# Eight spare raw slabs, an earlier bias load, and ScalarE shares in the values' bias and the norm

## The chip, the cores and the metric

The kernel runs on 8 cores of one Trainium2 chip. Each core computes 128 of the 1024 rows; no core waits for another. The metric is the device time of the slowest core in microseconds.

## The reference

One layer of a streaming encoder, with an input projection, two groups of attention heads, an output projection and a norm.

```python
proj = x @ w_in + b_in
qa, ka, va, ga, qb, kb, vb, gb, qi, ki, wi = jnp.split(proj, SPLIT_IDX, axis=-1)
ya = chunk_relpos_attention(qa, ka, va, rel_bias)          # 8 heads, a band of 640 keys
yb = indexed_sparse_attention(rope(qb), rope(kb), vb, rope(qi), rope(ki), wi, topk)   # 8 heads, one key head, 256 picked keys
y = jnp.concatenate([ya * jax.nn.silu(ga), yb * jax.nn.silu(gb)], axis=-1) @ w_out
ple = jax.nn.sigmoid(x @ w_pg + b_pg) * (p_i @ w_ple)
return layer_norm(ALPHA * x + y + ple, ln_g, ln_b)
```

`x` is 1024 x 2048, `w_in` 2048 x 6728, and all is float32.

## The kernel before

Weights come from HBM as 172 slabs of 128 x 1024 after a first stage; SyncE issues the loads in order. ScalarE casts each slab to a high part, VectorE (GpSimd for keys and values before block QB1) subtracts it from the raw slab for the low part, and TensorE takes three products of the parts for each piece of 128 columns. All engines walk one schedule: the blocks of slabs in a fixed order (`BLOCKS`), with the stages of attention between them. A raw slab's buffer comes free when its low part is made. From block QB1 on, the last of group B's projections, six spare buffers lie in `x_home`, the space of the activations; they are free when the last value block (V7) is done. Biased blocks are evicted by VectorE with a bias row in one shared buffer that GpSimd loads, and QB's rows are rotated by GpSimd.

Of the kernel before, what the change touches and what calls it, by code (L numbers as in the profile page):

```python
# [66 lines left out]

SLAB = 1024

RAW, SPLIT, SPARE, LEAD = 5, 4, 6, 3  # L70
FIRST_ITEMS = 2 * KT
DEEP = 3
SUBS = 4
# [34 lines left out]

ROW_SLAB = FIRST_SLAB["K3"]
RAW_SLOT, RAW_PREVIOUS, _users = [], [], {}
for _n in range(N_SLABS):
    _slots = list(range(RAW)) + ([RAW, RAW + 1] if _n < ROW_SLAB else [])
    if _n >= LATE_SLAB:
        _slots += range(RAW + 2, RAW + 2 + SPARE)
    _slot = min(_slots, key=lambda i: (_users.get(i, LATE_SLAB - 1 if i >= RAW + 2 else i - RAW - 2), i))
    RAW_SLOT.append(_slot)
    RAW_PREVIOUS.append(_users.get(_slot))
    _users[_slot] = _n  # L120
# [34 lines left out]
def make_schedule():  # L155

    order, start = [], {}
    for b in BLOCKS:
        start[b] = len(order)
        order += [("mm", b, s, j) for s, j in steps_of(b)]  # L160
    after = {n: [] for n in range(-1, len(order) + 16)}

    def put(n, *stage):
        after[min(n, len(order) - 1)].append(stage)

    end = {b: start[b] + len(steps_of(b)) - 1 for b in BLOCKS}

    stages = [(-1, ("first_evac",)), (-1, ("ki_rope",))]
    k0, q0, g0, k1, v1 = (start[b] for b in ("K0", "QA0", "GA0", "K1", "V1"))
    stages += [(k0 + 3, ("ki_turn", 0)), (k0 + 4, ("ki_turn", 1)), (k0 + 5, ("kb_rope",)), (k0 + 7, ("masks",))]  # L170
    dots = [q0 + 5, q0 + 7, g0 + 1, g0 + 3, g0 + 5, g0 + 7, k1 + 1, k1 + 3]
    stages += [(n, ("dots", h)) for h, n in enumerate(dots)]
    for b in BLOCKS:
        what, n = kind(b), number(b)
        if what == "K":
            stages.append((end[b], ("k_evac", n)))
        elif what == "V":

            spare = k1 + 1 if n == 0 else end[b]
            stages += [(end[b], ("v_evac", n)), (spare + 2 - (n == H_A - 1), ("v_turn", n, 0)), (spare + 3 + (0 < n < H_A - 1), ("v_turn", n, 1))]  # L180
            first, late = (k1 + 4, 0) if n == 0 else (start[b] + 1, 1)
            stages += [(first, ("scores", n)), (first + 1, ("least", n)), (first + 2, ("exp", n)), (first + 3, ("norm", n)), (first + 4, ("scale", n)),
                       (first + 4, ("turn", n, 0)), (first + 5 + late, ("turn", n, 1))]
            at = v1 + 3 if n == 0 else end[b] + 6
            stages += [(at, ("pv", n)), (at + 1, ("pv_sum", n))]
        else:
            if what != "PLE":
                stages.append((end[b] + (b == "OB2"), ("evac", b)))
            if what[0] == "G":
                stages += [(end[b] + 3, ("sigmoid", b)), (end[b] + 5, ("gate", b))]  # L190
            if what == "PG":
                stages += [(end[b] + 1, ("sigmoid", b)), (end[f"PLE{n}"] + 2, ("gate", b))]
            if what[0] == "Q":

                stages.append((start["V7"] + 4 if b == "QB0" else end[b] + (7 if b == "QB1" else 4), ("block_turn", b)))
    heavy = [start[b] + i for b in BLOCKS if kind(b) in "KV" and number(b) >= 2 for i in range(8)]
    heavy = [n for i, n in enumerate(heavy) if i % 4 != 3][:2 * ROUNDS]
    assert len(heavy) == 2 * ROUNDS
    for i, n in enumerate(heavy):
        stages.append((n, ("pick", i // 2, i % 2)))  # L200
    stages.append((heavy[-1] + 2, ("pick_mask",)))
    e = end["V7"]
    v7 = start["V7"]
    stages += [(v7 + 3, ("kb_turn", 0)), (v7 + 6, ("kb_turn", 1)), (e + 1, ("b_split", "v")), (start["PG3"], ("b_split", "y"))]
    for i in range(H_B):
        at = e + 3 + B_PERIOD[0] * i // B_PERIOD[1]

        sooner = 1 if i == H_B - 1 else 0
        stages += [(at + n - sooner * (what in ("y_hi", "y_lo")) - (i == 0 and what == "scale"), (what, H_A + i)) for what, n in B_STAGES.items()]
        stages += [(at + n - (i == 0 and r), ("turn", H_A + i, r)) for r, n in enumerate(B_TURNS)]  # L210
    assert at + B_STAGES["pv"] <= end["OA3"]
    for n, stage in sorted(stages, key=lambda s: s[0]):
        put(n, *stage)
    out = [("first", k) for k in range(KT)] + after[-1]
    for n, step in enumerate(order):
        out.append(step)
        out += after[n]
    return out + [("layer_norm",)]
# [91 lines left out]
def build_program(nc, shapes):  # L310
# [61 lines left out]


    first_ps = lambda half, a, b: banks[:, 4 * half:4 * half + 4, a:b]
    B_AT = {"k": 0, "v": SEQ, "y": 2 * SEQ, "q": 3 * SEQ, "slabs": 4 * SEQ}
    hi_flat, lo_flat = (t[:].rearrange("p s c -> p (s c)") for t in (hi, lo))
    past = lambda x, k, a, b: x[:, k * PAST + a:k * PAST + b]
    own = lambda x, k: x[:, OWN + k * P:OWN + (k + 1) * P]
# [25 lines left out]
    b_hi, b_lo, yb_hi, yb_lo = sem("b_hi"), sem("b_lo"), sem("yb_hi"), sem("yb_lo")  # L404
    dve_steps, root_in, root_ok, row_out = sem("dve_steps"), sem("root_in"), sem("root_ok"), sem("row_out")
    pool_steps, last_half = sem("pool_steps"), sem("last_half")
    row_pieces = [slice(j * COL, (j + 1) * COL) for j in range(3)] + [slice(3 * COL, 3 * COL + HALF), slice(3 * COL + HALF, D_MODEL)]
    b_parts = [s[1] for s in ORDER_OF["b_split"]]

# [15 lines left out]
    def raw_of(n):  # L425
# [2 lines left out]
            return raw[:, slot, :]  # L428
        if slot < RAW + 2:
            return row[:, (slot - RAW) * SLAB:(slot - RAW + 1) * SLAB]  # L430
        slot -= 2
        at = (slot - RAW) % 2 * X_COLS + B_AT["slabs"] + (slot - RAW) // 2 * SLAB
        return x_home[:, at:at + SLAB]

    def slab_parts(n):
# [90 lines left out]
        return kb if head >= H_A and head % 2 else prob  # L526

    def y_parts(k):
        at = slice(B_AT["y"] + k * P, B_AT["y"] + (k + 1) * P)
        return x_hi[:, at], x_lo[:, at]  # L530

    def score_cols(head):

# [24 lines left out]
    with es, nc.Block() as block:  # L558

        @block.sync  # L560
        def _(sp):
            def slab(n):
                if RAW_PREVIOUS[n] is not None:
                    wait_lo(sp, RAW_PREVIOUS[n])
                elif RAW_SLOT[n] >= RAW + 2:
                    sp.wait_ge(proj_done, DONE_AT["V7"])
                if n == 1:
# [19 lines left out]
        def _(pool):  # L587
# [32 lines left out]
            for step in SCHEDULE:  # L620
# [9 lines left out]
                    late_constants()  # L630
                if step[0] == "evac" and kind(step[1]) == "QB":

                    pool.wait_ge(bank_read, DONE_AT[step[1]])
                    rotate_own(nc.gpsimd, ch, HEAD_DIM // 2, D_IDX // 2).then_inc(row_ready, 1)
                if step[0] != "mm":
                    continue
                b, s = step[1], step[2:]
                if s == (3, 0) and b in BIASED[1:]:
                    bias_load(b)
                if b == "K3" and s == (1, 0):  # L640
                    for n in range(ROW_SLAB):
# [5 lines left out]
                if b == "OB0" and s == (2, 0):  # L647
# [1 line left out]
                    pool.wait_ge(b_lo, b_parts.index("v") + 1)  # L649
                    pool.wait_ge(turned, turn_no("turn", H_A + H_B - 1, 1) + 1)  # L650
                    pool.dma_start(ln_g, io["ln_g"].partition_broadcast(P)).then_inc(ln_in, 16)
                    pool.wait_ge(pick_mask_ok, 1)
                    pool.wait_ge(low_ok, H_A)
                    pool.dma_start(ln_b, io["ln_b"].partition_broadcast(P)).then_inc(ln_in, 16)

        @block.tensor
# [205 lines left out]
        def _(act):  # L862
# [24 lines left out]
            for step in SCHEDULE:  # L887
# [50 lines left out]
                elif what == "k_evac":  # L938
# [5 lines left out]
                    b0, b1 = (bank[i] for i in BANK_OF[f"K{h}"])  # L944
                    nc.scalar.activation(k_hi[:, 0:3 * P], b0[:, 0:3 * P], ACT.Identity, bias=bc)
                    nc.scalar.activation(k_hi[:, 3 * P:BAND], b1[:, 0:2 * P], ACT.Identity, bias=bc).then_inc(k_hi_ok, 1)
                elif what == "v_turn":
                    _, h, r = step

# [58 lines left out]
                elif what == "layer_norm":  # L1008
                    act.wait_ge(root_in, 1)
                    nc.scalar.activation(dev[:, 1:2], dev[:, 0:1], ACT.Sqrt).then_inc(root_ok, 1)  # L1010

        @block.vector
        def _(dve):
# [155 lines left out]
            for step in SCHEDULE:  # L1169
# [96 lines left out]
                elif what == "v_evac":  # L1266
# [7 lines left out]
                    bc = bias_cols[:, H_A + h:H_A + h + 1]  # L1274
                    b0, b1 = (bank[i] for i in BANK_OF[f"V{h}"])
                    nc.vector.tensor_scalar(v_t[:, 0:3 * P], b0[:, 0:3 * P], bc, None, ALU.add).then_inc(bank_read, 1)
                    nc.vector.tensor_scalar(v_t[:, 3 * P:BAND], b1[:, 0:2 * P], bc, None, ALU.add).then_inc(bank_read, 1)
                elif what == "v_turn":
                    _, h, r = step
                    tiles = turned_tiles(h, r)  # L1280
# [23 lines left out]
                elif what == "layer_norm":  # L1304
# [2 lines left out]
                    ch.link(nc.vector.bn_aggr(mean_var[:], stats[:]))  # L1307
                    nc.vector.tensor_scalar(dev[:, 0:1], mean_var[:, 1:2], LN_EPS, None, ALU.add).then_inc(root_in, 1)
                    dve.wait_ge(ln_in, 32)

                    def centred(j):
                        at = bass.ts(j, COL)
                        ch.step(nc.vector.scalar_tensor_tensor(row[:, at], row[:, at], mean_var[:, 0:1], ln_g[:, at], ALU.subtract, ALU.mult))  # L1313


                    centred(0)
                    dve.wait_ge(root_ok, 1)
                    ch.link(nc.vector.reciprocal(dev[:, 2:3], dev[:, 1:2]))
                    for at in row_pieces:
                        if at.start and at.start % COL == 0:  # L1320
                            centred(at.start // COL)
                        ch.wait()
                        nc.vector.scalar_tensor_tensor(row[:, at], row[:, at], dev[:, 2:3], ln_b[:, at], ALU.mult, ALU.add).then_inc(row_out, 1)  # L1323


def rotary_frequencies():
# [64 lines left out]
```

## Time and profile before

| | before |
|---|---|
| median of 3 runs | 579.99 us (577.4 to 580.88) |
| the profiled execution | 580.21 us, its span 578.4 us (core 2, the slowest) |
| spans of cores 0 to 7 | 578.3, 572.2, 578.4, 572.5, 573.0, 573.8, 576.5, 575.1 us |
| PE, PEld busy | 556.2 us (96%), 509.7 us (88%) |
| DVE, ACT, POOL busy | 425.5 us (74%), 281.1 us (49%), 108.5 us (19%) |
| DMA | 111.75 MB, mean 193 GB/s |
| shares of the chain that ended last | PE 81%, DVE 7%, DMA 6% |

A busy PE is TensorE with products in its pipeline, whose ends are modelled. PEld is its loading of weights. DVE is VectorE, ACT ScalarE, POOL GpSimd, SP SyncE. A wait names the instruction that came last of those waited for. The time of an execution is a little above the longest span.

### The profile page before, as it was taken

What the parts mean: (1) busy time and instruction counts of PE and PEld (TensorE: products, weight loads), DVE (VectorE), ACT (ScalarE), POOL (GpSimd) and SP (SyncE); (2) the same over time, 40 slices, a digit from 0 to 9 for tenths busy, and PEclk for the clock granted to TensorE, in tenths of its full rate; (3) what the DMA queues carried; (4) which work ended last, traced back from release to release, by engine and by line L of the source; (5) the groups of instructions that cost most, each with busy time, mean ns of one, the idle gap of its engine ahead of it and who ended that gap; (6) DMA issues with size and microseconds to landing.
All of it is one profiled execution on the core that took longest, in us unless ns stands there. A gap on an engine that the chain in (4) does not pass through costs nothing.

```text
span 578.4 us, 8643 instructions; the slowest of 8 cores (572.2 to 578.4 us)
## 1 busy us (share of the span) xinstructions
PE 556.2 (96%) x3340; PEld 509.7 (88%) x3340; DVE 425.5 (74%) x633; ACT 281.1 (49%) x410; POOL 108.5 (19%) x80
## 2 busy tenths in 40 slices
PE   7999999999999999999999999999999799999993
PEld 5999999778999989989989989989988688888882
DVE  3778674995326687676788678677478879989997
ACT  4654323676422262362362262352366668786770
POOL 2000710005332025015007015019003100000000
PEclk9999999999999999999999999999999989999998
DMA  8978893999113158267268257265279999987961
GB/s 203 273 213 223 250 165 108 286 295 288 58 62 101 37 158 240 104 172 219 74 181 242 78 146 246 74 167 162 63 195 330 286 333 310 284 256 259 274 237 73
DMA packets 32585, 111.75 MB, mean 193 GB/s; under 512 B 3888, under 2 KB 6336, under 8 KB 32160
## 3 DMA queue, kind: packets, MB, share of 16 engines
q1 hardware_dynamic: 30240, 102.32, 59.9%
q0 software_dynamic: 2304, 8.88, 6.1%
q8 instruction: 26, 0.43, 0.3%
q14 instruction: 15, 0.12, 0.1%
HBM read 110.13 MB, written 1.05 MB: 192 GB/s over the span
## 4 chain that ended last, share of the span: by engine, by line
PE 81%; DVE 7%; DMA 6%; POOL 2%; issue 2%; ACT 1%; SPq 1%; DVEq 0%; ACTq 0%
PE banks L662 74%; PE banks L776 3%; PE banks L857 3%; DMA x_home<-in_w_slabs 2%; DVE slab_lo L1030 2%; DMA raw<-in_x_t 1%; DMA raw<-in_w_slabs 1%; DMA bias_row<-in_b_rows 1%; PE banks L858 1%; SPq L577 1%; PE banks L821 1%; ACT slab_hi L877 1%; PE banks L822 1%; DVE row L1323 0%; DVE row L1313 0%
## 5 line engine op out<-in xcount | busy, mean ns | idle before, releaser
L877 ACT CAST slab_hi<-raw 128x1024 fp32r<-128x1024 f32 (+2 forms) x135 | 127.2, 954 | 75.4 <-PE banks L662 49.5
L1030 DVE TENSOR_TENSOR slab_lo<-raw,slab_hi 128x1024 fp32r<-128x1024 f32 (+2 forms) x107 | 113.5, 1077 | 22.2 <-ACT slab_hi L877 13.4
L662 PE MATMUL banks<-slab_hi,x_hi 128*128 128x512 f32 (+3 forms) x330 | 124.6, 377 | 2.8 <-DVE x_lo L1025 1.7
L662 PE MATMUL banks<-x_hi,slab_hi 128*128 128x384 f32 (+1 forms) x512 | 121.0, 312 | 0.8 <-POOL slab_lo L625 0.7
L662 PE MATMUL banks<-slab_hi,x_lo 128*128 128x512 f32 (+3 forms) x330 | 121.4, 368 | 0.0
L662 PE MATMUL banks<-slab_lo,x_hi 128*128 128x512 f32 (+3 forms) x330 | 121.0, 367 | 0.0
L662 PE MATMUL banks<-x_hi,slab_lo 128*128 128x384 f32 (+1 forms) x512 | 119.2, 309 | 0.0
L662 PE MATMUL banks<-x_lo,slab_hi 128*128 128x384 f32 (+1 forms) x512 | 119.2, 309 | 0.0
L625 POOL TENSOR_TENSOR slab_lo<-raw,slab_hi 128x1024 fp32r<-128x1024 f32 x28 | 67.9, 2444 | 245.9 <-ACT slab_hi L877 245.9
L662 PEld LDWEIGHTS banks<-x_hi,slab_hi 128*128 128x128 f32 x512 | 79.8, 188 | 2.1 <-POOL slab_lo L625 1.3
L662 PEld LDWEIGHTS banks<-x_hi,slab_lo 128*128 128x128 f32 x512 | 79.3, 188 | 0.0
L662 PEld LDWEIGHTS banks<-x_lo,slab_hi 128*128 128x128 f32 x512 | 79.3, 188 | 0.0
L662 PEld LDWEIGHTS banks<-slab_hi,x_hi 128*128 128x128 f32 x330 | 62.0, 188 | 12.0 <-DVE x_lo L1025 2.0
L662 PEld LDWEIGHTS banks<-slab_hi,x_lo 128*128 128x128 f32 x330 | 62.0, 188 | 9.9
L662 PEld LDWEIGHTS banks<-slab_lo,x_hi 128*128 128x128 f32 x330 | 62.2, 188 | 8.2
L1030 DVE TENSOR_TENSOR slab_lo<-x_home,slab_hi 128x1024 fp32r<-128x1024 f32 x32 | 38.5, 1219 | 5.1 <-ACT slab_hi L877 5.0
L883 ACT CAST prob_t<-banks 128x512 fp32r<-128x512 f32 (+1 forms) x34 | 17.4, 511 | 50.5 <-PE banks L776 50.5
L1223 DVE MAX8 best<-score 128x8 f32<-128x1024 f32 x32 | 39.1, 1223 | 1.3 <-DVE block_row L1124 0.2
L1218 DVE MATCH_REPLACE8 score<-best,score 128x1024 f32<-128x1024 f32 x32 | 38.7, 1209 | 0.0
L1036 DVE TENSOR_TENSOR prob_t<-banks,prob_t 128x512 fp32r<-128x512 f32 (+1 forms) x34 | 20.1, 592 | 25.2 <-ACT prob_t L883 25.2
L877 ACT CAST slab_hi<-x_home 128x1024 fp32r<-128x1024 f32 x32 | 33.3, 1051 | 9.2 <-DMA x_home<-in_w_slabs 4.7
L968 ACT ACTIVATE y_prob<-banks,low 128x640 f32<-128x640 f32 (+1 forms) x12 | 10.8, 903 | 35.1 <-DVE low L1152 35.1
(200 smaller groups left out, 722.8 us busy)
## 6 DMA issues: line engine op xcount, KB each, us to landing
raw<-in_w_slabs SPq DMA_DIRECT2D x119, 512.0 KB, 6.5
x_home<-in_w_slabs SPq DMA_DIRECT2D x40, 512.0 KB, 8.3
row<-in_w_slabs SPq DMA_DIRECT2D x13, 512.0 KB, 7.0
raw<-in_x_t SPq DMA_DIRECT2D x11, 512.0 KB, 5.9
bias_row<-in_b_rows POOLq DMA_DIRECT2D x13, 256.0 KB, 6.9
row<-in_x_t SPq DMA_DIRECT2D x4, 512.0 KB, 6.7
raw<-in_w_first SPq DMA_DIRECT2D x12, 164.0 KB, 4.7
toeplitz<-in_toep POOLq DMA_DIRECT2D x8, 128.0 KB, 5.8
```

Of the source, the lines that this page charges most:

```text
L577: sp.dma_start(raw_of(n)[:, 0:w], src).then_inc(raw_in[RAW_SLOT[n]], 16)
L625: nc.gpsimd.tensor_tensor(l, raw_of(done)[:, at], f(h), ALU.subtract).then_inc(pool_lo_ok, 1)
L662: last = nc.tensor.matmul(o, ll if p == 2 else lh, rl if p == 1 else rh, start=first and p == 0 and opens, stop=final and p == 2 and closes)
L776: last = nc.tensor.transpose(o, t, i)
L857: nc.tensor.matmul(two(pv_ps[:, 0:2 * P]), vh, pt[:, i, :, :], start=i == 0, stop=False)
L877: last = nc.scalar.copy(h, raw_of(n)[:, at])
L883: last = nc.scalar.copy(dst, src)
L968: nc.scalar.activation(prob_of(h)[:, 0:tiles_of(h) * P], s_ps[:, score_cols(h)], ACT.Exp, bias=low[:], scale=-1.0, accum_out=total[:]).the ...
L1030: last = nc.vector.tensor_tensor(l, raw_of(n)[:, at], f(h), ALU.subtract)
L1036: last = nc.vector.tensor_tensor(dst, src, f(h), ALU.subtract)
L1218: nc.vector.match_replace(out=score[:], in_to_replace=best[:], in_values=score[:], imm_value=TAKEN).then_inc(picked, 1)
L1223: nc.vector.max(best[:], score[:]).then_inc(picked, 1)
```

## The change

Two spare buffers more, now eight: two in the masks' tile (free after the pick of keys, and after the last band mask), four in the space of eight activation tiles that the first half of V7 has read, and two that are free after V7 as before. The places of B's queries, values and products in `x_hi` and `x_lo` move accordingly. GpSimd issues the bias load of GB1 before it rotates QB1, not in GB1's fourth slab. ScalarE evicts the second part of each value block, and VectorE waits for it before it counts the bank as read. In the norm, ScalarE computes (x - mean) / std of three quarters of the row in four pieces, and VectorE multiplies and adds; the first quarter stays as it was. Two turnings of the indexer's keys and the second turning of the first values come one or two steps later.

```diff
-RAW, SPLIT, SPARE, LEAD = 5, 4, 6, 3
+RAW, SPLIT, SPARE, LEAD = 5, 4, 8, 3
...
+MASK_SLOTS, HALF_SLOTS = (RAW + 2, RAW + 3), tuple(range(RAW + 4, RAW + 8))
+SPARE_AFTER = (0, 1) + (2,) * 4 + (3,) * 2
...
-        _slots += range(RAW + 2, RAW + 2 + SPARE)
-    _slot = min(_slots, key=lambda i: (_users.get(i, LATE_SLAB - 1 if i >= RAW + 2 else i - RAW - 2), i))
+        _slots += [i for i in range(RAW + 2, RAW + 2 + SPARE) if i not in MASK_SLOTS or _n < FIRST_SLAB["OB0"]]
+    _slot = min(_slots, key=lambda i: (_users.get(i, LATE_SLAB + SPARE_AFTER[i - RAW - 2] if i >= RAW + 2 else i - RAW - 2), i))
...
-    stages += [(k0 + 3, ("ki_turn", 0)), (k0 + 4, ("ki_turn", 1)), (k0 + 5, ("kb_rope",)), (k0 + 7, ("masks",))]
+    stages += [(k0 + 4, ("ki_turn", 0)), (k0 + 6, ("ki_turn", 1)), (k0 + 5, ("kb_rope",)), (k0 + 7, ("masks",))]
...
-            stages += [(end[b], ("v_evac", n)), (spare + 2 - (n == H_A - 1), ("v_turn", n, 0)), (spare + 3 + (0 < n < H_A - 1), ("v_turn", n, 1))]
+            stages += [(end[b], ("v_evac", n)), (spare + 2 - (n == H_A - 1), ("v_turn", n, 0)), (spare + 3 + (n < H_A - 1), ("v_turn", n, 1))]
...
-    B_AT = {"k": 0, "v": SEQ, "y": 2 * SEQ, "q": 3 * SEQ, "slabs": 4 * SEQ}
+    B_AT = {"k": 0, "q": SEQ, "half_slabs": 2 * SEQ, "v": 4 * SEQ, "y": 5 * SEQ, "slabs": 6 * SEQ}
...
                 if RAW_PREVIOUS[n] is not None:
                     wait_lo(sp, RAW_PREVIOUS[n])
+                elif RAW_SLOT[n] == MASK_SLOTS[0]:
+                    sp.wait_ge(pick_mask_ok, 1)
+                elif RAW_SLOT[n] == MASK_SLOTS[1]:
+                    sp.wait_ge(low_ok, H_A)
+                elif RAW_SLOT[n] in HALF_SLOTS:
+                    x_half_free(sp)
                 elif RAW_SLOT[n] >= RAW + 2:
                     sp.wait_ge(proj_done, DONE_AT["V7"])
...
                 if step[0] == "evac" and kind(step[1]) == "QB":
+                    if step[1] == "QB1":
+                        bias_load("GB1")
                     pool.wait_ge(bank_read, DONE_AT[step[1]])
                     rotate_own(nc.gpsimd, ch, HEAD_DIM // 2, D_IDX // 2).then_inc(row_ready, 1)
...
-                if s == (3, 0) and b in BIASED[1:]:
+                if s == (3, 0) and b in BIASED[1:] and b != "GB1":
                     bias_load(b)
...
+                elif what == "v_evac":
+                    h = step[1]
+                    if h:
+                        act.wait_ge(turned, turn_no("turn", h, 1) + 1)
+                    else:
+                        act.wait_ge(kb_roped, 1)
+                    act.wait_ge(proj_done, DONE_AT[f"V{h}"])
+                    nc.scalar.activation(v_t[:, 3 * P:BAND], bank[BANK_OF[f"V{h}"][1]][:, 0:2 * P], ACT.Identity,
+                                         bias=bias_cols[:, H_A + h:H_A + h + 1]).then_inc(v_part, 1)
...
                 elif what == "layer_norm":
                     act.wait_ge(root_in, 1)
                     nc.scalar.activation(dev[:, 1:2], dev[:, 0:1], ACT.Sqrt).then_inc(root_ok, 1)
+                    act.wait_ge(shift_ok, 1)
+                    act.wait_ge(bank_read, DONE_AT["OB3"])
+                    for at in row_pieces[1:]:
+                        nc.scalar.activation(row[:, at], row[:, at], ACT.Identity, bias=dev[:, 3:4], scale=dev[:, 2:3]).then_inc(centred, 1)
...
-                    nc.vector.tensor_scalar(v_t[:, 3 * P:BAND], b1[:, 0:2 * P], bc, None, ALU.add).then_inc(bank_read, 1)
+                    dve.wait_ge(bank_read, DONE_AT[f"V{h}"] - 1)
+                    dve.wait_ge(v_part, h + 1)
+                    dve.sem_inc(bank_read, 1)
...
-                    centred(0)
+                    at = row_pieces[0]
+                    ch.step(nc.vector.scalar_tensor_tensor(row[:, at], row[:, at], mean_var[:, 0:1], ln_g[:, at], ALU.subtract, ALU.mult))
                     dve.wait_ge(root_ok, 1)
                     ch.link(nc.vector.reciprocal(dev[:, 2:3], dev[:, 1:2]))
-                    for at in row_pieces:
-                        if at.start and at.start % COL == 0:
-                            centred(at.start // COL)
-                        ch.wait()
-                        nc.vector.scalar_tensor_tensor(row[:, at], row[:, at], dev[:, 2:3], ln_b[:, at], ALU.mult, ALU.add).then_inc(row_out, 1)
+                    nc.vector.tensor_scalar(dev[:, 3:4], mean_var[:, 0:1], dev[:, 2:3], -1.0, ALU.mult, ALU.mult).then_inc(shift_ok, 1)
+                    nc.vector.scalar_tensor_tensor(row[:, at], row[:, at], dev[:, 2:3], ln_b[:, at], ALU.mult, ALU.add).then_inc(row_out, 1)
+                    for j, at in enumerate(row_pieces[1:]):
+                        dve.wait_ge(centred, j + 1)
+                        ch.link(nc.vector.tensor_tensor(row[:, at], row[:, at], ln_g[:, at], ALU.mult))
+                        nc.vector.tensor_tensor(row[:, at], row[:, at], ln_b[:, at], ALU.add).then_inc(row_out, 1)
```

## Rows read from the trace of the kernel before

**Rows 1.** Waits of TensorE, core 2: us in total, times, longest us.

```profile
PE banks L854 <- DVE prob_t L1036: 4.1, 2, 3.8
...
PE banks L776 <- DVE v_lo L1036: 0.9, 1, 0.9
```

**Rows 2.** Chain of waits, core 2: start us, us, what.

```profile
442.61 1.65 POOL block_row L542
...
449.81 5.73 DMA bias_row<-in_b_rows
...
571.51 0.67 DVE row L1313
```

**Rows 3.** Stretches; busy of PE, PEld, DVE, ACT, POOL; clock; DMA share; GB/s.

```profile
415.00:420.00 5.00, 5.00 (x38) 5.00 (x37) 1.45 (x3) 1.78 (x4) 0.00 (x0) 1.00 0.00 0
...
460.00:465.00 5.00, 2.07 (x13) 2.07 (x14) 4.67 (x8) 3.97 (x6) 0.54 (x1) 0.87 1.01 362
465.00:470.00 5.00, 5.00 (x24) 4.28 (x24) 3.10 (x5) 1.93 (x4) 0.00 (x0) 0.79 1.00 341
```

More of the change, by code:

```diff
@@ L406, in build_program @@
     pool_steps, last_half = sem("pool_steps"), sem("last_half")
+    shift_ok, centred = sem("shift_ok"), sem("centred")
+    v_part = sem("v_part")
     row_pieces = [slice(j * COL, (j + 1) * COL) for j in range(3)] + [slice(3 * COL, 3 * COL + HALF), slice(3 * COL + HALF, D_MODEL)]
@@ L430, in raw_of @@
             return row[:, (slot - RAW) * SLAB:(slot - RAW + 1) * SLAB]
-        slot -= 2
-        at = (slot - RAW) % 2 * X_COLS + B_AT["slabs"] + (slot - RAW) // 2 * SLAB
+        if slot in MASK_SLOTS:
+            at = (slot - MASK_SLOTS[0]) * SLAB
+            return late[:, at:at + SLAB]
+        first, at = (HALF_SLOTS[0], "half_slabs") if slot in HALF_SLOTS else (HALF_SLOTS[-1] + 1, "slabs")
+        at = (slot - first) % 2 * X_COLS + B_AT[at] + (slot - first) // 2 * SLAB
         return x_home[:, at:at + SLAB]
@@ L528, in y_parts @@
     def y_parts(k):
-        at = slice(B_AT["y"] + k * P, B_AT["y"] + (k + 1) * P)
-        return x_hi[:, at], x_lo[:, at]
+        at = B_AT["y"] + k * P if k < H_A else B_AT["q"] + (k - H_A) * P
+        return x_hi[:, at:at + P], x_lo[:, at:at + P]
     def score_cols(head):
@@ L651, in _ @@
                     pool.dma_start(ln_g, io["ln_g"].partition_broadcast(P)).then_inc(ln_in, 16)
-                    pool.wait_ge(pick_mask_ok, 1)
-                    pool.wait_ge(low_ok, H_A)
+                    for slot in MASK_SLOTS:
+                        wait_lo(pool, max(n for n in range(N_SLABS) if RAW_SLOT[n] == slot))
                     pool.dma_start(ln_b, io["ln_b"].partition_broadcast(P)).then_inc(ln_in, 16)
@@ L1309, in _ @@
                     dve.wait_ge(ln_in, 32)
-                    def centred(j):
-                        at = bass.ts(j, COL)
-                        ch.step(nc.vector.scalar_tensor_tensor(row[:, at], row[:, at], mean_var[:, 0:1], ln_g[:, at], ALU.subtract, ALU.mult))
-                    centred(0)
+                    at = row_pieces[0]
+                    ch.step(nc.vector.scalar_tensor_tensor(row[:, at], row[:, at], mean_var[:, 0:1], ln_g[:, at], ALU.subtract, ALU.mult))
                     dve.wait_ge(root_ok, 1)
                     ch.link(nc.vector.reciprocal(dev[:, 2:3], dev[:, 1:2]))
-                    for at in row_pieces:
-                        if at.start and at.start % COL == 0:
-                            centred(at.start // COL)
-                        ch.wait()
-                        nc.vector.scalar_tensor_tensor(row[:, at], row[:, at], dev[:, 2:3], ln_b[:, at], ALU.mult, ALU.add).then_inc(row_out, 1)
+                    nc.vector.tensor_scalar(dev[:, 3:4], mean_var[:, 0:1], dev[:, 2:3], -1.0, ALU.mult, ALU.mult).then_inc(shift_ok, 1)
[4 more added lines that the diff above has]
+                        nc.vector.tensor_tensor(row[:, at], row[:, at], ln_b[:, at], ALU.add).then_inc(row_out, 1)
 def rotary_frequencies():
```

## The prediction

> Where the change acts, TensorE sets the pace: late in the kernel it works without a pause except for waits that end on VectorE. The largest is 3.8 us, once, before a product with the values (L854) [rows 1]. The chain of waits goes back from it over VectorE to the load of gate's bias row, issued at 449.81 us, after GpSimd's rotation, which begins at 442.61 us [rows 2]. VectorE works in order, so everything behind the biased eviction stands still until that row has landed. Issued ahead of the rotation, the load starts some 7 us sooner, which is more than the wait. After the pause the granted clock is 0.87 and then 0.79 in two stretches of 5 us, a loss of (0.13 + 0.21) x 5 = 1.7 us, which should go with it [rows 3].
>
> The spare slabs fill a hole: from 415 to 420 us DMA moves nothing, and from 460 us its share is 1.0 [rows 3]. Nearly all slab waits there are hidden behind products, so I price this at 0.3 us beyond the bias. The later turning of values and the shared eviction take about half of the 0.9 us wait at L776 [rows 1]; the shared eviction is otherwise off the path. In the norm VectorE keeps two passes for each piece, now without its scalar operand, against 0.67 us for the first pass of a piece [rows 2]; I give it 0.4 us.
>
> Sum: 3.8 + 1.7 + 0.3 + 0.4 + 0.4 = 6.6 us. It counts on the slowest cores only: spans run from 572.2 to 578.4 us, and the quick core has little of the wait.
>
> The strongest way to slower: ScalarE, in order, now waits for the end of each of the eight value products before it may cast on, and if a cast of about 1 us is exposed each time, 8 us come back and the time is 581.4 us.
>
> I predict 573.4 us, 569.8 to 577.2, with chances of 0.60 for faster by over 1%, 0.37 for within 1%, and 0.03 for slower.

## The result and the profile after

The change took the kernel from a median of 577.75 us (577.27 to 580.88, 6 runs) to 574.33 us (572.99 to 574.96, 6 runs). The ratio of the runs is 0.9915, with an interval of 0.9896 to 0.9934: 4.9 us of 577.75, or 0.85%. By the medians it is 3.4 us. The kernel before was run 19 times more beside the experiments, with a median of 577.90 us (574.68 to 578.85); against these the change gains 3.6 us. It is faster beyond its uncertainty, and within 1%. All medians and ratios leave out runs in a slower state, in which the cores of a die show a lower clock: two of the kernel before (639.70 and 643.31 us), one with the bias and the slabs (596.51 us) and one with the shared eviction alone (643.93 us).

The page of the kernel after, core 0, the slowest: span, busy time, and the granted clock in 40 slices.

```profile
span 573.0 us, 8665 instructions; the slowest of 8 cores (568.9 to 573.0 us)
...
PE 554.2 (97%) x3340; PEld 508.7 (89%) x3340; DVE 421.0 (73%) x627; ACT 286.1 (50%) x422; POOL 107.6 (19%) x80
...
PEclk9999999999999999999999999999999999999997
```

Between the two pages VectorE gave up 4.5 us of busy time and ScalarE took on 5.0 us. Core 2, the slowest before at 578.4 us, now has a span of 570.8 us. Its waits of TensorE, which answer to [rows 1] (us in total, times, longest us):

```profile
PE banks L679 <- DVE x_lo L1055: 3.2, 1, 3.2
PE banks L798 <- DVE ident L1045: 1.2, 1, 1.2
PE banks L679 <- DVE slab_lo L1060: 1.1, 1, 1.1
PE banks L838 <- DVE score L1241: 0.3, 1, 0.3
PE banks L793 <- DVEq L1309: 0.3, 1, 0.3
PE banks L679 <- DVE score L1241: 0.2, 1, 0.2
```

Both rows of [rows 1] are gone: no wait at the product with the values is left on this core, and none on v_lo. The two longest that are left (L1055, L1045) lie in the first stage; the others are of 1.1 us and less. In the trace of the kernel before, core 2's load of the bias row, issued at 449.81 us, took 9.2 us to land, and VectorE evicted GB1 (the gate block behind QB1) right then, after standing idle for 1.84 us. This is its eviction in the timeline (start us, length us, in brackets idle us before it):

```profile
459.10 0.69 DVE L1124 TENSOR_TENSOR block_row<-banks,bias_row 128x512 f32<-128x512 f32 x1 [1.84 <-issue]
```

After the change, the same core's GpSimd and then VectorE, which answer to the two first rows of [rows 2]:

```profile
437.86 0.54 POOL L608 DMA_DIRECT2D bias_row<-in_b_rows  x1 [34.98 <-DVE block_row L1154]
438.41 0.89 POOL L551 TENSOR_TENSOR block_row<-block_row,own_tab 128x256 f32<-128x256 f32 x1
```

```profile
436.88 0.68 DVE L1154 TENSOR_TENSOR block_row<-banks,bias_row 128x512 f32<-128x512 f32 x1
452.25 0.68 DVE L1154 TENSOR_TENSOR block_row<-banks,bias_row 128x512 f32<-128x512 f32 x1
```

The load is issued right behind QB1's eviction and ahead of the rotation, and GB1's eviction follows 15.4 us behind QB1's. Four stretches of this core, with the columns of [rows 3]:

```profile
410.00:415.00 5.00, 5.00 (x38) 5.00 (x37) 1.38 (x3) 1.18 (x2) 0.00 (x0) 1.00 0.62 210
415.00:420.00 5.00, 5.00 (x38) 4.96 (x37) 1.81 (x5) 2.61 (x5) 0.00 (x0) 1.00 0.00 0
...
460.00:465.00 5.00, 5.00 (x25) 4.11 (x25) 4.58 (x8) 4.03 (x6) 0.00 (x0) 1.00 0.95 329
465.00:470.00 5.00, 5.00 (x31) 4.23 (x29) 3.71 (x6) 2.26 (x3) 0.00 (x0) 1.00 1.00 314
```

DMA now moves slabs before V7 ends: 210 GB/s from 410 to 415 us, where it had moved nothing before. The hole from 415 to 420 us is still there. The granted clock stays at 1.00 where it had been 0.87 and 0.79. The gain is found by marks on VectorE, read from the timelines of all 8 cores of each kernel. A is the start of the second pair of evictions to `kv_b` in the first stage (L1067 in the kernel before), B of V7's eviction, C of QB1's, and E of the norm's aggregate (L1339). The text below calls cores at the least value undisturbed. Least and most over the cores, us:

| kernel | A to B | B to C | B to E | longest wait at the product with the values | ratio to before |
|---|---|---|---|---|---|
| before | 355.1 to 356.7 | 16.2 to 19.4 | 141.0 to 146.9 | 3.8 | |
| bias alone | 355.1 to 356.6 | 16.2 to 17.8 | 140.8 to 141.9 | 0.9 | 0.9960 (0.9945 to 0.9975) |
| spare slabs alone | 355.1 to 356.4 | 16.2 to 16.2 | 140.7 to 142.7 | 1.8 | 0.9968 (0.9951 to 0.9984) |
| bias and slabs | 355.1 to 356.1 | 16.2 to 16.2 | 140.7 to 140.8 | none | 0.9955 (0.9938 to 0.9971) |
| turnings and shared eviction | 353.6 to 353.8 | 16.1 to 17.4 | 140.8 to 143.3 | 2.3 | 0.9990 (0.9973 to 1.0007) |
| turnings alone | 353.9 to 354.3 | 16.4 to 18.1 | 140.7 to 146.3 | 3.8 | not timed so |
| shared eviction alone | 354.8 to 356.9 | 16.1 to 18.0 | 140.7 to 146.0 | 2.5 | not timed so |
| the whole change | 353.6 to 355.7 | 16.1 to 16.1 | 140.7 to 140.8 | none | 0.9915 (0.9896 to 0.9934) |

The last ratio is against the 6 runs of the kernel before that stand above, the others against the 19; against the 19 the median of the whole change has 0.9938. From E to VectorE's last instruction it is 6.63 to 6.64 us in every kernel with the old norm, and 6.75 to 6.77 us after.

### The profile page after: what moved, and what is told of

It reads as the page before. It is cut to its first block and busy times, and to the rows that moved or that the text cites. A ratio compares the mean times of both kernels' runs of the same rounds, so it can differ in the third digit from the quotient of the medians.

```text
span 573.0 us, 8665 instructions; the slowest of 8 cores (568.9 to 573.0 us)
## 1 busy us (share of the span) xinstructions
PE 554.2 (97%) x3340; PEld 508.7 (89%) x3340; DVE 421.0 (73%) x627; ACT 286.1 (50%) x422; POOL 107.6 (19%) x80
## 5 line engine op out<-in xcount | busy, mean ns | idle before, releaser
L1060 DVE TENSOR_TENSOR slab_lo<-raw,slab_hi 128x1024 fp32r<-128x1024 f32 (+2 forms) x106 | 112.1, 1070 | 21.7 <-ACT slab_hi L894 12.0
L1060 DVE TENSOR_TENSOR slab_lo<-x_home,slab_hi 128x1024 fp32r<-128x1024 f32 x26 | 31.6, 1230 | 2.7 <-ACT slab_hi L894 2.5
L608 POOL DMA_DIRECT2D bias_row<-in_b_rows x13 | 7.0, 541 | 126.9 <-DVE block_row L1154 126.9
L894 ACT CAST slab_hi<-x_home 128x1024 fp32r<-128x1024 f32 x26 | 27.0, 1049 | 5.0 <-PE banks L679 5.0
```

What stands on the lines that cost most here:

```text
L608: pool.dma_start(bias[:], io["b_rows"][n].partition_broadcast(P)).then_inc(bias_in, 16)
L894: last = nc.scalar.copy(h, raw_of(n)[:, at])
L1060: last = nc.vector.tensor_tensor(l, raw_of(n)[:, at], f(h), ALU.subtract)
```

## The experiments

**GB1's bias alone.** The kernel before with

```diff
+                    if step[1] == "QB1":
+                        bias_load("GB1")
                     pool.wait_ge(bank_read, DONE_AT[step[1]])
...
-                if s == (3, 0) and b in BIASED[1:]:
+                if s == (3, 0) and b in BIASED[1:] and b != "GB1":
```

> The kernel before with one part of the change: GB1's bias row is loaded ahead of the rotation. Before, TensorE waited up to 3.8 us at the product with the values (L854), most on the cores whose eviction of QB1 came latest (19.35 us behind V7's on core 2, 16.2 us on cores 1 and 4). If the order of the bias load is the main cause: the wait at the product with the values falls under 0.5 us on every core, the eviction of GB1 comes about 15.4 us behind QB1's or sooner, and the kernel gains 3 us or more. If the late slabs are the main cause: the lag of QB1's eviction stays between 16 and 19.4 us, some wait at the product stays, and the gain is under 1.5 us.

Measured: 575.66 us against 577.90, ratio 0.9960, a gain of 2.3 us. The longest wait on any core fell from 3.8 to 0.9 us; it is on core 7:

```profile
PE banks L856 <- DVE prob_t L1038: 0.9, 1, 0.9
```

QB1's eviction is still late (16.2 to 17.8 us behind V7's), but GB1's comes 15.4 us behind it on most cores and 16.0 us at most. Neither set of numbers holds whole: the wait is nearly gone, as the first theory has it, and the time gained is less than its 3 us.

**The spare slabs alone.** The kernel before with

```diff
-RAW, SPLIT, SPARE, LEAD = 5, 4, 6, 3
+RAW, SPLIT, SPARE, LEAD = 5, 4, 8, 3
+MASK_SLOTS, HALF_SLOTS = (RAW + 2, RAW + 3), tuple(range(RAW + 4, RAW + 8))
...
+                elif RAW_SLOT[n] in HALF_SLOTS:
+                    x_half_free(sp)
```

and what belongs to it: the places in `x_hi` and `x_lo`, and a load of the norm that now waits for the spare buffers in the masks' tile.

> The kernel before with one other part: eight spare slabs in place of six, six of them free before V7 ends, and the places in x_hi and x_lo that go with it. If the order of the bias load is the main cause: GB1's bias row still starts after the rotation, about 8 us behind QB1's eviction, the waits at the product with the values stay at 1 to 4 us, and the gain is under 1.5 us. If the late slabs are the main cause: QB1's eviction comes 16.1 us behind V7's on every core, the transfers of the bias row find less traffic, the wait at the product falls to about 1 us or under, and the gain is 3 us or more. If both lie in one chain, of which either link can be taken out, this and the kernel with the earlier bias alone each gain 3 us or more, and both parts together gain hardly more than one.

Measured: 575.68 us against 577.90, ratio 0.9968, a gain of 1.8 us, though the bias load still stands behind the rotation. Core 7, VectorE's evictions of QB1 and GB1 in the timeline, and the wait of TensorE:

```profile
436.61 0.68 DVE L1135 TENSOR_TENSOR block_row<-banks,bias_row 128x512 f32<-128x512 f32 x1
454.45 0.69 DVE L1135 TENSOR_TENSOR block_row<-banks,bias_row 128x512 f32<-128x512 f32 x1 [2.32 <-DMA bias_row<-in_b_rows]
```

```profile
PE banks L865 <- DVE prob_t L1047: 1.8, 1, 1.8
```

VectorE still stands 2.32 us for the bias row, as before. But QB1's eviction is 16.2 us behind V7's on all cores, so the same delay begins earlier against TensorE, and a wait of 1.8 us is the most that comes of it. No set of numbers holds whole here either: the eviction and the wait are near what was expected if both lie in one chain, but neither part alone gained 3 us. Why QB1's eviction was late shows in the kernel before, in ScalarE's timeline on core 2 (idle us before, and what ended it):

```profile
426.69 1.05 ACT L877 CAST slab_hi<-x_home 128x1024 fp32r<-128x1024 f32 x1 [0.85 <-DMA x_home<-in_w_slabs]
...
431.11 1.05 ACT L877 CAST slab_hi<-x_home 128x1024 fp32r<-128x1024 f32 x1 [1.95 <-DMA x_home<-in_w_slabs]
432.73 1.05 ACT L877 CAST slab_hi<-x_home 128x1024 fp32r<-128x1024 f32 x1 [0.58 <-DMA x_home<-in_w_slabs]
...
437.96 1.05 ACT L877 CAST slab_hi<-x_home 128x1024 fp32r<-128x1024 f32 x1 [1.17 <-DMA x_home<-in_w_slabs]
```

The six slabs that could be loaded only when V7 was done landed too late for ScalarE. VectorE takes low parts and evictions in order, so QB1's eviction came behind them, at 441.85 us. TensorE had products enough and showed there only two waits, 0.6 us at V7's eviction and 0.3 us at a product with the values; the delay reached it only some 17 us after QB1's eviction.

**Both.** The kernel before with the two edits above.

> The kernel before with both: the earlier bias load and the eight spare slabs; the values' bias, the turnings and the norm stay as before. If these two parts carry the late stretch: QB1's eviction 16.1 us behind V7's, GB1's 15.4 us behind that, and from QB1's eviction to the aggregate of the norm about 124.6 us on every core, as with the whole change, and a gain of 2.5 to 4 us, with the rest of the change's gain (about 1.5 us) missing from the stretch before V7. If instead the shared eviction of values is needed for the late stretch, some core keeps over 125.5 us there.

Measured: 575.39 us against 577.90, ratio 0.9955, a gain of 2.6 us: little beyond one of the two. The intervals of the three ratios overlap, so the times alone do not tell these kernels apart; the traces do. From B to E it is 140.7 to 140.8 us on all cores, as with the whole change, and the waits of core 0 behind 420 us are one row:

```profile
PE banks L789 <- DVE y_prob L1290: 0.6, 1, 0.6
```

Both edits cut the same chain. The shared eviction is not needed for it, and the stretch from A to B is as before.

**The turnings and the shared eviction.** The kernel before with

```diff
-    stages += [(k0 + 3, ("ki_turn", 0)), (k0 + 4, ("ki_turn", 1)), ...
+    stages += [(k0 + 4, ("ki_turn", 0)), (k0 + 6, ("ki_turn", 1)), ...
...
-... (spare + 3 + (0 < n < H_A - 1), ("v_turn", n, 1))]
+... (spare + 3 + (n < H_A - 1), ("v_turn", n, 1))]
...
+                    nc.scalar.activation(v_t[:, 3 * P:BAND], bank[BANK_OF[f"V{h}"][1]][:, 0:2 * P], ACT.Identity,
+                                         bias=bias_cols[:, H_A + h:H_A + h + 1]).then_inc(v_part, 1)
```

and VectorE's side of the shared eviction, as in the whole change.

> The kernel before with the other parts that act before V7 ends: the turnings of the indexer's keys and of the first values come later, and ScalarE evicts the second part of the values. The stretch from the first stage's eviction to V7's was 355.1 to 356.7 us before and 353.7 us on most cores with the whole change. If these parts carry that difference: 353.7 to 354.3 us here, the 0.9 us wait on v_lo gone, the waits at the product with the values as before, a gain of 1 to 2 us. If the gain there came from the spare slabs or from quieter memory: 355 us or more here and a gain under 0.5 us. The exchange of the bank between two engines could also cost time: then this kernel is not faster.

Measured: 577.54 us against 577.90. A to B is 353.6 to 353.8 us on all cores, 1.5 us less than the 355.1 us of undisturbed cores before. The time does not show it: ratio 0.9990, and the interval holds 1. The late wait is still there, on core 1:

```profile
PE banks L856 <- DVE prob_t L1047: 2.3, 1, 2.3
PE banks L778 <- DVEq L1290: 0.3, 1, 0.3
```

It differs between cores and executions, and the slowest core decides. So the 1.5 us stand in the trace of each core, and no time of a whole kernel shows them by themselves.

**The two apart,** each looked at by its trace alone; the edits are the two halves of the diff above.

> The kernel before with the later turnings alone (the indexer's keys, and the second turning of the first values); VectorE still evicts both parts of the values. With these turnings and the shared eviction together the stretch from the first stage's eviction to V7's was 353.66 us on nearly all cores, against 355.1 to 355.2 us on the undisturbed cores without them. If the turnings carry it, by the waits of 0.9 us on v_lo and 0.3 us on the indexer's keys that they take away: 353.9 us or less here. If the shared eviction carries it, by freeing VectorE of eight instructions of 0.47 us: 354.9 us or more here. The late stretch should be as before, with waits at the product with the values.

> The kernel before with the shared eviction of the values alone; all turnings at their old places. If the turnings carry the 1.5 us of the stretch from the first stage's eviction to V7's: 354.8 us or more here, and the 0.9 us wait on v_lo still there. If the shared eviction carries it: 353.9 us or less. If the two share it: about 354.4 us in both kernels.

Measured from A to B: 353.9 to 354.1 us with the turnings alone on seven cores (354.3 on the eighth), 354.8 to 354.9 us with the shared eviction alone on five. So the turnings give 1.2 us and the shared eviction 0.3 us. The rows agree for the turnings: with them alone the waits on v_lo (0.9 us) and on the indexer's keys (0.3 us) are gone, and one of 0.2 us is new. With the eviction alone, core 1 of that kernel has both old waits:

```profile
PE banks L778 <- DVE v_lo L1047: 0.9, 1, 0.9
PE banks L778 <- DVE score L1089: 0.3, 1, 0.3
PE banks L778 <- DVEq L1290: 0.3, 1, 0.3
```

The last row is the wait for V7's eviction, which had been 0.6 us; it lies behind B. Where the 0.3 us between A and B come from, no wait of TensorE shows.

## Why the prediction was right in its direction and mostly in its cause, and where it missed

The forecast was 573.4 us, within 569.8 to 577.2, and 574.33 us was measured. The forecast gain was 6.6 us; the ratio gives 4.9 and the medians 3.4. That the time came within 1 us is in part luck: the forecast was reckoned from 579.99 us, the median of three runs of the kernel before, and six runs have 577.75, from which 6.6 us would have led to 571.2. The likeliest case had been put beyond 1% with 0.60; the measured 0.85% lies within it.

The main cause of the gain is a pause of TensorE late in the kernel, up to 3.8 us on the slowest cores, with the clock that is lost behind it. Before, the stretch from V7's eviction to the norm's aggregate took 141.0 to 146.9 us by core; after, it takes 140.7 to 140.8 us on all eight. The forecast read this from the trace: a wait of 3.8 us and 1.7 us of lower clock. On core 2 the stretch fell by 6.1 us. So the two terms fit that execution; but it was one of 580.21 us, and the pause differs between cores and executions. Taken as the gain of the median run, the two terms were too large: the two edits that remove the pause, the earlier bias load and the spare slabs, gained 2.6 us together, not 5.5.

The step that gave this to the order of the bias load alone, and took the spare slabs as worth 0.3 us because the waits for slabs were hidden, failed in its reason. The earlier bias load alone brings the worst core's stretch to 141.9 us and the time to 575.66 us, where the kernel before took 577.90; the spare slabs alone, with the bias load where it was, bring 142.7 us and 575.68 us; both bring 140.8 us and 575.39 us. So the slabs do add only some 0.3 us to the earlier bias load (less than the runs can tell), but by themselves they gain 1.8 us. Either one takes most, because the pause had two causes in line. Slabs came late to ScalarE, QB1's eviction came late on VectorE behind them, and GB1's bias row started only after that and after the rotation. The forecast saw the waits for slabs hidden from TensorE and took hidden for free; but VectorE handed their delay on to the bias row.

The term for the values was too small. Later turnings and shared eviction were put at 0.4 us together, about half of one wait of 0.9 us. From the first stage to V7 they gave 1.5 us on the cores without other delays: 1.2 us by the turnings alone, which take the whole 0.9 us wait on the values' low part and another of 0.3 us, and leave a new one of 0.2 us; and 0.3 us by the shared eviction alone. This is read from traces; with these two parts alone the kernel's time did not move beyond its noise (ratio 0.9990, 0.9973 to 1.0007).

The term for the norm had the wrong sign: 0.4 us were forecast as gain and about 0.1 us was lost (6.63 to 6.75 us from the aggregate to VectorE's last instruction). The chain of waits after, core 0, in the norm (start us, us, what):

```profile
565.25 0.22 DVE dev L1346
...
565.49 0.82 ACT row L1040
566.32 0.02 issue
566.34 0.70 DVE row L1350
...
567.07 0.69 DVE row L1351
...
569.09 0.35 DVE row L1350
...
569.46 0.42 DVE row L1351
```

VectorE still passes over each piece twice. A pair of passes over 512 columns went from 1.45 us (571.43 to 572.88 in the timeline before) to 1.33 us, and the last quarter of the row stayed at about 1.66 us. Against these two gains of 0.12 us stands 0.35 us at the start: one small instruction more for the shift, and VectorE's first piece after it, which now waits for ScalarE's 0.82 us. The Trainium skill (VectorE: DVE Perf Modes, "The TRN2 errata — SBUF-src ops pay a fixed extra latency per instruction") has 691 ns for an fp32 tensor_tensor of 512 elements, by a formula with a fixed term. The trace agrees, with 0.69 us, and with 0.42 us for 256: two halves cost 0.84 us. Giving the subtraction and the scale to ScalarE made a pass shorter (0.69 us instead of 0.74 or 0.75), and no pass went.

The rule that the sum counts on the slowest cores held, and it also cuts the sum. From core 2 to core 2 the span fell by 7.6 us, but from slowest to slowest only from 578.4 to 573.0 us. With the late stretch equal on all cores, the slowest is now set ahead of it. Core 0 took 355.7 us from the first stage to V7 where the quickest take 353.6, and it left the first stage 2.4 us after core 1. TensorE's waits on core 0 show most of that (us in total, times, longest us): in the first stage for low parts of the activations (the first two rows, 4.1 us against 1.9 us on core 1), and before V7 for low parts that GpSimd makes (the third, none on core 1). No run tried to take these away.

```profile
PE banks L679 <- DVE x_lo L1060: 2.6, 2, 1.9
PE banks L679 <- DVE x_lo L1055: 1.5, 1, 1.5
PE banks L679 <- POOL slab_lo L640: 1.3, 2, 0.8
```

The feared way to a slower kernel, ScalarE standing at the end of each value product, did not show: with the shared eviction alone, five of the eight cores were 0.3 us quicker to V7 than the quickest before.

## What to carry to other kernels

A transfer whose wait is hidden from the busiest engine can still set the time, where an engine that works in order carries its delay to a later load; follow the late instruction back through every engine before a slab wait is priced at nothing. Where two parts of a change cut the same chain, their gains are not added: with the bias load moved alone the kernel gained 2.3 us, with more spare slabs alone 1.8 us, with both 2.6 us. A pause read from the slowest core of one execution is not the gain of the median run: here 5.5 us were read and 2.6 us came of it. And look at the passes that are left before arithmetic is moved to an idle engine: in this norm the busy engine kept as many, and 0.1 us was lost.

## What the runs showed of the hardware

What a pause costs in clock is not given by its length. Here are three cores of three kernels; the columns are the stretch and its length, busy us of PE, PEld, DVE, ACT and POOL, the granted clock, the DMA share and GB/s. First the kernel before, core 7, whose wait was 2.5 us:

```profile
455.00:460.00 5.00, 3.09 (x15) 2.23 (x13) 3.21 (x6) 1.87 (x4) 0.54 (x1) 1.00 0.96 320
460.00:465.00 5.00, 4.38 (x28) 3.98 (x29) 4.64 (x7) 4.17 (x6) 0.00 (x0) 1.00 1.03 370
```

The kernel with the turnings alone, core 4, whose wait was 2.2 us:

```profile
455.00:460.00 5.00, 2.84 (x16) 2.33 (x15) 4.67 (x9) 3.68 (x6) 0.54 (x1) 0.88 0.96 320
460.00:465.00 5.00, 5.00 (x25) 4.37 (x25) 3.10 (x5) 2.18 (x3) 0.00 (x0) 0.78 1.05 373
```

The kernel with the shared eviction alone, core 6, whose wait was 1.9 us:

```profile
455.00:460.00 5.00, 3.05 (x14) 2.41 (x13) 4.68 (x7) 3.24 (x5) 0.54 (x1) 0.87 1.00 327
460.00:465.00 5.00, 5.00 (x19) 4.42 (x19) 3.15 (x6) 1.58 (x3) 0.00 (x0) 0.50 1.03 392
465.00:470.00 5.00, 5.00 (x24) 4.11 (x23) 3.57 (x4) 3.76 (x6) 0.00 (x0) 0.95 1.00 313
```

The first kept 2.4 GHz throughout. The third ran a whole stretch of 5 us at 0.50, the lower level of 1.2 GHz, and lost (0.13 + 0.50 + 0.05) x 5 = 3.4 us, more than the wait itself. In the kernel before, the three slowest cores (576.5 to 578.4 us) were the three that lost clock: from GB1's eviction to the aggregate they took 110.2 us, the other five 108.6. The Trainium skill (TensorE: Matmul & The Clock Gate, Part 1) says that "the default state is throttled, and activity releases the throttle", and that the number of slow products at a kernel's start differs between runs of one kernel. The traces here show such a spread behind a pause in the middle of a kernel, with a loss of 0 to 3.4 us after waits of 1.9 to 2.5 us.

The spare slabs did not make the bias row's transfer quicker. GB1's load took 7.8 to 9.7 us from issue to landing on the eight cores before, 7.3 to 9.8 us with the spare slabs alone and 6.9 to 11.4 us with the whole change: what helped was starting it earlier.
